# Block sums of the down projection on the SyncE queue, and the weight sums at the head of each gather

## The chip, the cores and the metric

The program runs on 1 core of one Trainium2 chip. The metric is the device time of one execution in microseconds. The kernel before takes 2833.14 us (median of three runs, 2828.41 to 2834.55). Engines are named as the profile names them: PE (TensorE), DVE (VectorE), ACT (ScalarE), POOL (GpSimd), SP (SyncE, which only issues DMAs here).

## The reference

The program is one transformer block followed by a second, hybrid layer. Only the feed-forward part of the first block is touched. In float32:

```python
h = rms_norm(x, norm_mlp[i]) * (1 + sc_f) + sh_f
x = x + g_f * (jnp.square(jax.nn.relu(h @ w_mlp_in[i])) @ w_mlp_out[i])
```

h is 1024 x 1024, w_mlp_in 1024 x 4096, w_mlp_out 4096 x 1024. Attention, the modulation before it, and the second layer (pooling, a recurrent mixer, routed experts) are the same instructions in both kernels.

## The kernel before

The feed-forward part is `stage_out_mlp`. It has an up phase (h @ w_mlp_in, relu, square) and a down phase (hidden @ w_mlp_out). Both use a 7-product scheme for 2 x 2 block products: seven products of sums of blocks instead of eight products of blocks, with DVE making the sums.

**Up phase.** 32 pairs (16 pairs of hidden column tiles, twice, for the two halves of the tokens; n counts them, `FPAIRS` is 16). The products of a pair are m1, m5, m6, m7, m2, m4, m3, each of 8 recorded matmuls, in a ring of 8 PSUM banks. A pair needs 1024 KB of weights (`pair_weights(n)`, in one of two buffers) and four sums of them (`sums_of(n)`, four DVE operations). `gather(n)` is DVE's work on a pair's products: u2, u3, u4, c22, c11, c21, c12, each an addition that frees a bank. Product m6 of pair n+1 goes into the bank that c22 of pair n frees. m5 of a pair waits for the first of its four sums.

**Weight blocks of the down phase.** The down phase uses the scheme twice over (7 outer times 7 inner products), so w_mlp_out is turned during the up phase into 49 sums for each block and kept in the DRAM tensor `t_rows`. There are `SUBS` = 16 such blocks. A block is read into `xres` (1024 KB), DVE makes its sums in four steps of two operations (`sub_sums(s, n)`), and 3136 KB go back to `t_rows`. The four steps stand between the additions of `gather`. The position of each is counted in slots: slot 7n + i is the i-th place in the gather of pair n, and the steps of block s begin at slot `made_from(s)` = 18 + 49s/4 and take four slots in a row. There is one buffer: the next block is read only after the store of the last one has landed. In the kernel before POOL issues all of this: four DMAs for the load, seven for the store (L1431 to L1435).

**SP's queue.** SP issues its DMAs in program order, and a wait in it holds back everything behind it. In the up phase it issues the pair weights, from pair 17 on the store of each pair's hidden tiles (`hidden_store`, 512 KB), and near the end the return of the residual (`x_back`: 8 loads of 512 KB into `xres`, after the last store of a block). `pair_weights(n)` waits until PE is done with pair n-2.

**Down phase.** 14 passes (7 outer products for each half of the tokens) of 8 quads. A quad needs 896 KB of `t_rows`, in a ring of four buffers (`down_sums_in`). The hidden tiles of the second half of the tokens come back from DRAM in passes 5 to 7 (`hidden_load`, 16 DMAs of 512 KB). In the last pass PE also turns eight groups of the residual (`turn_residual`), each through the same PSUM bank, which ACT must have copied out before the next one.

Of the kernel before, what the change touches and what calls it, by code (L numbers as in the profile page):

```python
# [1030 lines left out]

def stage_out_mlp(nc, main, tail, early, w1, w2, w_head, t_rows, hid_rows, x_rows, sub_in, sub_out, xres, ada_acc, b_ada, cols, modc, gates, ones, ident):

# [8 lines left out]
    with Scope(nc, "mlp") as s:  # L1042
# [56 lines left out]
        summed, tokens, whole, copied, ended = (s.sem(n) for n in "summed tokens whole copied ended".split())  # L1099
        clamped, parked, sub_made = (s.sem(n) for n in "clamped parked sub_made".split())  # L1100
        hid_out, hid_in, x_back = [s.sem("hid_out0"), s.sem("hid_out1")], [s.sem("hid_in0"), s.sem("hid_in1")], s.sem("x_back")
# [53 lines left out]
        def made_from(s):  # L1155
            return 18 + 49 * s // 4

        sub_steps = {made_from(s) + n: (s, n) for s in range(SUBS) for n in range(4)}

        def quad_done(eng, g, j):  # L1160
# [16 lines left out]
        def operand_there(eng, g):  # L1177
            h, name = g // HALF_PASSES, OUTER[g % HALF_PASSES]
            if name in ("m5", "m6", "m7", "m3"):
                eng.wait_ge(side_made, side_at(h, name))  # L1180
            elif h:
                eng.wait_ge(hid_in[0 if name == "m1" else 1], 16 * QUADS)
            else:
                eng.wait_ge(squared, 4 * FPAIRS)
# [5 lines left out]
        with nc.Block() as block:  # L1190
            @block.sync
            def _(sp):
                def pair_weights(n):
# [5 lines left out]
                    sp.dma_start(w1s[:, n % 2, :, :], w1[n % FPAIRS]).then_inc(w1_in[n % 2], 16)  # L1199

                def hidden_store(n):
                    sp.wait_ge(squared, 4 * n + 4)
                    sp.dma_start(hid_rows[n - FPAIRS], staged[:, n % 2, :]).then_inc(hid_out[n % 2], 16)

                def down_sums_in(n):
                    g, j = n // QUADS, n % QUADS
                    if n < RING:
                        sp.wait_ge(sub_out, 7 * 16 * SUBS)
                        sp.wait_ge(up, 7 * (2 * FPAIRS - 1 if n < 2 else 2 * FPAIRS))
                        sp.wait_ge(summed, 4 * (2 * FPAIRS - 1 if n < 2 else 2 * FPAIRS))  # L1210
                    if n == 3:
                        for out in hid_out:
                            sp.wait_ge(out, 8 * FPAIRS)
                    if n >= RING:
                        quad_done(sp, (n - RING) // QUADS, (n - RING) % QUADS)
                    sp.dma_start(ring[n % RING][:, 0:14 * P], t_rows[IN_PLACE[OUTER[g % HALF_PASSES]], j].rearrange("p c n -> p (c n)")
                                 ).then_inc(t_in[n % RING], 16)

                def hidden_load(o, j):
                    sp.wait_ge(side_made, side_at(0, "m7" if o == 0 else "m3"))  # L1220
                    sp.dma_start(main[:, j, 2 * o * NB:(2 * o + 2) * NB], hid_rows[2 * j + o]).then_inc(hid_in[o], 16)

# [7 lines left out]
                for n in range(2 * FPAIRS):  # L1230
                    if 1 <= n < 2 * FPAIRS - 1:
                        pair_weights(n + 1)
                    if n > FPAIRS:
                        hidden_store(n - 1)
                    if n == made_from(SUBS - 1) // 7 + 2:
                        sp.wait_ge(sub_out, 7 * 16 * SUBS)
                        for t in range(TT):
                            sp.dma_start(xres[:, t, :], x_rows[t * P:(t + 1) * P, :]).then_inc(x_back, 16)
                    if n == 2 * FPAIRS - 1:
                        down_sums_in(0)  # L1240
                        down_sums_in(1)
# [3 lines left out]
                for n in range(RING, PASSES * QUADS):  # L1245
                    down_sums_in(n)
                    if 5 * QUADS + 6 <= n < 6 * QUADS + 6:
                        hidden_load(0, n - 5 * QUADS - 6)
                    if 6 * QUADS + 6 <= n < 7 * QUADS + 6:
                        hidden_load(1, n - 6 * QUADS - 6)  # L1250
                    if n == 13 * QUADS + RING - 1:
# [7 lines left out]
            def _(pe):  # L1259
# [120 lines left out]
                def down_pass(g):  # L1380
# [13 lines left out]
                    for j in range(2, QUADS - 2):  # L1394
                        for name in PRODUCTS:
                            down_product(g, j, name)
                            if g == PASSES - 1 and name in ("m5", "m2"):
                                turn_residual(2 * j - 4 + ("m5", "m2").index(name))
                    for name in PRODUCTS:
# [120 lines left out]
            def _(dve):  # L1520
# [39 lines left out]
                def sub_sums(s, n):  # L1560
# [5 lines left out]
                    if n == 0:  # L1566
                        dve.wait_ge(sub_in, 64 * s + 64)
                        if s:
                            dve.wait_ge(sub_out, 7 * 16 * s)
                        nc.vector.tensor_tensor(outer[0], sub_12, b11, ALU.subtract).then_inc(sub_made, 1)  # L1570
# [16 lines left out]
                def gather(n, j, next_tokens):  # L1587
# [54 lines left out]
                def side_sums(g):  # L1642
                    h, name = g // HALF_PASSES, OUTER[g % HALF_PASSES]
                    X, Y = by_side
                    if name == "m5":
                        if h:
                            dve.wait_ge(hid_in[0], 16 * QUADS)
                            dve.wait_ge(hid_in[1], 16 * QUADS)
                            dve.wait_ge(whole, 7 * (g - HALF_PASSES + 3))
# [1964 lines left out]
def first_program(nc, A, scope, xres, f_rows, t_rows, hid_rows, x_rows, consts):  # L3614
# [17 lines left out]
    early = scope.sb("early", [P, 8 * NB])  # L3632
    stage_out_mlp(nc, main, tail, early[:], A["w1"], A["w2"], A["w_head"], t_rows, hid_rows, x_rows, scope.sem("sub_in"), scope.sem("sub_out"), xres, ada_acc, A["b_ada"], cols, modc, gates, ones, ident)
    return main, tail, early[:], gates, norm[:]
# [157 lines left out]
```

## Time and profile before

| | |
|---|---|
| median of 3 runs | 2833.14 us |
| profiled execution | 2834.55 us, span 2832.8 us |
| PE busy | 2610.9 us, 92% of the span |
| DVE busy | 1636.2 us, 58% |
| ACT busy | 873.5 us, 31% |
| POOL busy | 399.9 us, 14% |

The span is what the profiler recorded from the first to the last instruction. The up phase lies between 742 and 1248 us of it, the down phase between 1248 and 1619 us. The stage before and the one behind are not touched.

### The profile page before, as it was taken

The numbers are of one execution on the slowest core, as the hardware profiler recorded it, in microseconds if no ns is written. First come the engines' busy times: TensorE is split into PE (matmuls) and PEld (weight loads), VectorE is DVE, ScalarE is ACT, GpSimd is POOL, SyncE is SP. The second block draws the span as 40 slices with busy tenths as digits, with TensorE's granted clock in tenths as the row PEclk, the third lists the DMA queues.
The fourth block names the chain that finished last, engine by engine and source line by source line (L and its number), as shares of the span: only waits on it lengthen the run. The fifth ranks groups of instructions, "written<-read, shape, count | busy, mean of one in ns | idle before, by whom it ended". The sixth has DMA issues, their size and how long they took to land. (4 is left out here: it accounts for less than half of the span.)

```text
span 2832.8 us, 55797 instructions
## 1 busy us (share of the span) xinstructions
PE 2610.9 (92%) x22330; PEld 1884.3 (67%) x22330; DVE 1636.2 (58%) x4094; ACT 873.5 (31%) x2171; POOL 399.9 (14%) x587
## 2 busy tenths in 40 slices
PE   6999999999988778689999999999999899999996
PEld 4888856654677666578878747777777755544443
DVE  5443278875564655446636437888888856522225
ACT  3111056541322221211100125666666610200002
POOL 0000033310022211200000000111111100453312
PEclk9999999999999889899999999999999999999998
DMA  5010144330356566688898640010000020699995
GB/s 240 31 60 31 37 156 144 127 105 1 119 206 234 195 234 234 243 302 299 322 355 298 252 187 15 17 28 28 11 21 28 18 109 38 225 396 399 400 379 200
DMA packets 129044, 476.08 MB, mean 168 GB/s; under 512 B 13200, under 2 KB 22928, under 8 KB 119840
## 3 DMA queue, kind: packets, MB, share of 16 engines
q1 hardware_dynamic: 106464, 379.84, 36.2%
q0 software_dynamic: 22336, 92.82, 8.8%
q8 instruction: 174, 2.85, 0.4%
q14 instruction: 70, 0.57, 0.1%
HBM read 375.55 MB, written 97.06 MB: 167 GB/s over the span
## 5 line engine op out<-in xcount | busy, mean ns | idle before, releaser
L2194 PE MATMUL mixing_ps<-all_main,pre_ws 64*64 64x256 f32 x3072 | 247.7, 378 | 0.0
L3281 PE MATMUL ex_ps<-all_main,ex_xT 128*128 128x512 f32 x496 | 223.4, 593 | 3.2 <-DVE ex_xT L3439 2.1
L1321 PE MATMUL mlp_ps<-all_tail,mlp_w2s 128*128 128x256 f32 x512 | 134.6, 423 | 77.0 <-issue 76.9
L1321 PEld LDWEIGHTS mlp_ps<-all_tail,mlp_w2s 128*128 128x128 f32 x512 | 109.3, 216 | 99.2 <-issue 78.4
L3281 PEld LDWEIGHTS ex_ps<-all_main,ex_xT 128*128 128x128 f32 x496 | 91.6, 190 | 108.0 <-issue 102.1
L1503 ACT ACTIVATE all_gates<-all_gates 128x256 f32<-128x256 f32 x128 | 52.6, 411 | 338.9 <-DVE all_gates L1558 338.7
L2194 PEld LDWEIGHTS mixing_ps<-all_main,pre_ws 64*64 64x64 f32 x3072 | 133.7, 134 | 19.7 <-issue 0.5
L254 PE MATMUL qkv_ps<-qkv_wq,h_hT 128*128 128x256 f32 x576 | 133.2, 383 | 2.9 <-DVE h_hT L547 2.9
L1321 PE MATMUL mlp_ps<-all_main,all_early 128*128 128x256 f32 x512 | 123.0, 384 | 4.2 <-DMA all_early<-in_w 3.7
L1363 PE MATMUL mlp_ps<-mlp_w2s 128*128 128x256 f32 x448 | 125.7, 382 | 0.0
L254 PEld LDWEIGHTS qkv_ps<-qkv_wq,h_hT 128*128 128x128 f32 x576 | 110.6, 192 | 19.4 <-issue 4.1
L1321 PE MATMUL mlp_ps<-all_main,mlp_w2s 128*128 128x256 f32 x512 | 123.0, 384 | 0.0
L1363 PE MATMUL mlp_ps<-mlp_w2s,all_main 128*128 128x256 f32 x336 | 98.2, 387 | 17.7 <-DMA mlp_w2s<-t_rows 17.5
L3231 POOL DMA_INDIRECT all_main<-h_rows,ex_idx x112 | 106.6, 951 | 49.3 <-issue 27.0
L1321 PEld LDWEIGHTS mlp_ps<-all_main,all_early 128*128 128x128 f32 x512 | 97.9, 192 | 19.1 <-DMA all_early<-in_w 4.0
L1635 DVE TENSOR_TENSOR mlp_w2s<-all_main 128x512 f32<-128x512 f32 x28 | 19.3, 691 | 157.7 <-PE mlp_ps L1363 139.7
L1321 PEld LDWEIGHTS mlp_ps<-all_main,mlp_w2s 128*128 128x128 f32 x512 | 99.1, 194 | 14.1
L2616 DVE STREAM_TRANSPOSE all_tail<-all_tail 64x128 f32<-64x128 f32 (+1 forms) x336 | 100.4, 304 | 9.3
L2889 PE MATMUL mixing_ps<-all_main 128*128 128x512 f32 x224 | 102.2, 600 | 0.7 <-PEq L2126 0.7
L2458 ACT COPY all_tail<-mixing_ps 128x256 f32<-128x256 f32 (+2 forms) x264 | 86.2, 347 | 38.1 <-PE mixing_ps L2296 34.4
L1363 PEld LDWEIGHTS mlp_ps<-mlp_w2s 128*128 128x128 f32 x448 | 85.9, 192 | 11.9
L1570 DVE TENSOR_TENSOR all_xres<-all_xres 128x512 f32<-128x512 f32 x16 | 11.1, 692 | 143.2 <-DMA all_xres<-in_w 143.2
(515 smaller groups left out, 5710.6 us busy)
## 6 DMA issues: line engine op xcount, KB each, us to landing
all_main<-in_w_gu SPq DMA_DIRECT2D x31, 2048.0 KB, 14.2
t_rows<-all_xres POOLq DMA_DIRECT2D x112, 448.0 KB, 7.0
mlp_w2s<-t_rows SPq DMA_DIRECT2D x56, 896.0 KB, 6.4
all_early<-in_w SPq DMA_DIRECT2D x32, 1024.0 KB, 6.6
all_early<-t_rows SPq DMA_DIRECT2D x28, 896.0 KB, 6.2
all_tail<-t_rows SPq DMA_DIRECT2D x28, 896.0 KB, 5.5
att_wa<-in_w_ada SPq DMA_DIRECT2D x32, 512.0 KB, 4.0
all_xres<-in_w POOLq DMA_DIRECT2D x64, 256.0 KB, 4.0
```

Of the source, the lines that this page charges most:

```text
L254: last = nc.tensor.matmul(ps[:, bank_of[c, i, name], 0:HN], lhsT=weights(k), rhs=moving(k), start=k == 0, stop=k == HK - 1)
L1321: last = nc.tensor.matmul(ps[:, bank(n, name), 0:QB], lhsT=weights(k), rhs=moving(k), start=k == 0, stop=k == HK - 1)
L1363: last = nc.tensor.matmul(ps[:, PRODUCTS.index(name), 0:QB].rearrange("p (c t) -> p c t", c=2), lhsT=lhsT, rhs=rhs, start=j == 0, stop=j = ...
L1503: nc.scalar.activation(corner[name], corner[name], ACT.Relu).then_inc(clamped, 1)
L1570: nc.vector.tensor_tensor(outer[0], sub_12, b11, ALU.subtract).then_inc(sub_made, 1)
L1635: nc.vector.tensor_tensor(s1, x21, x22, ALU.add).then_inc(in_made, 1)
L2194: last = nc.tensor.matmul(ps[heads(m), banks[half], 0:UT], lhsT=ws[heads(half), n, k, heads(m)], rhs=columns(k, heads(half)), start=(k == ...
L2458: nc.scalar.copy(dst, src).then_inc(steps.sem, 1)
L2616: ins_of(*args, **kw).then_inc(dve_w.sem, 1)
L2889: last = nc.tensor.matmul(ps[:, 2 * (t % 2) + n, :], lhsT=mixT[:, k, t * P:(t + 1) * P], rhs=ws[:, k, n * NB:(n + 1) * NB], start=(k == 0) ...
L3231: nc.gpsimd.indirect_dma_start(out=xg[:, n, a * QD:(a + 1) * QD], out_offset=None, in_=h_quarters, in_offset=bass.IndirectOffsetOnAxis(ap= ...
L3281: last = nc.tensor.matmul(pg[:, n % 2, :], lhsT=(xT[:, n % 2, :] if x is None else x)[:, k * P:(k + 1) * P], rhs=gu[n][:, k, :], start=(k ...
```

## The change

Four things. The loads and stores of the weight blocks move from POOL to SP, one DMA for a store, two for a load, at slots `made_from(s)` + 5 and `made_from(s-1)` + 8 of SP's own loop over the pairs. `sums_of(n+1)` moves from behind c22 to the head of `gather(n)`. The hidden tiles come back in two DMAs of 4096 KB instead of 16. The two turned groups of the residual in each quad of the last pass stand together at the quad's end.

```diff
         sub_steps = {made_from(s) + n: (s, n) for s in range(SUBS) for n in range(4)}
+        sub_stores = {made_from(s) + 5: s for s in range(SUBS)}
+        sub_loads = {made_from(s - 1) + 8 if s else 10: s for s in range(SUBS)}
...
+                def sub_load(s):
+                    if s:
+                        sp.wait_ge(sub_out, 16 * s)
+                    else:
+                        sp.wait_ge(parked, 16 * TT)
+                    sp.dma_start(sub_all[:, 0:3, 0:4, :], w2[s // 2, s % 2, :, 0:3]).then_inc(sub_in, 16)
+                    sp.dma_start(sub_12, w2[s // 2, s % 2, :, 3]).then_inc(sub_in, 16)
+
+                def sub_store(s):
+                    sp.wait_ge(sub_made, 8 * s + 8)
+                    sp.dma_start(t_rows[:, s // 2, :, s % 2, :].rearrange("o p n -> p o n"),
+                                 sub_all[:, :, 1:8, :].rearrange("p o i n -> p o (i n)")).then_inc(sub_out, 16)
...
-                def hidden_load(o, j):
+                def hidden_load(o):
                     sp.wait_ge(side_made, side_at(0, "m7" if o == 0 else "m3"))
-                    sp.dma_start(main[:, j, 2 * o * NB:(2 * o + 2) * NB], hid_rows[2 * j + o]).then_inc(hid_in[o], 16)
+                    sp.dma_start(main[:, :, 2 * o * NB:(2 * o + 2) * NB],
+                                 hid_rows.rearrange("(j o) p c -> o p j c", o=2)[o]).then_inc(hid_in[o], 16)
...
-                    if n > FPAIRS:
-                        hidden_store(n - 1)
-                    if n == made_from(SUBS - 1) // 7 + 2:
-                        sp.wait_ge(sub_out, 7 * 16 * SUBS)
-                        for t in range(TT):
-                            sp.dma_start(xres[:, t, :], x_rows[t * P:(t + 1) * P, :]).then_inc(x_back, 16)
+                    for i in range(7):
+                        at = 7 * n + i
+                        if at in sub_stores:
+                            sub_store(sub_stores[at])
+                        if at in sub_loads:
+                            sub_load(sub_loads[at])
+                        if i == 3 and n > FPAIRS:
+                            hidden_store(n - 1)
+                        if at == made_from(SUBS - 1) + 6:
+                            sp.wait_ge(sub_out, 16 * SUBS)
+                            for t in range(TT):
+                                sp.dma_start(xres[:, t, :], x_rows[t * P:(t + 1) * P, :]).then_inc(x_back, 16)
...
-                    if 5 * QUADS + 6 <= n < 6 * QUADS + 6:
-                        hidden_load(0, n - 5 * QUADS - 6)
-                    if 6 * QUADS + 6 <= n < 7 * QUADS + 6:
-                        hidden_load(1, n - 6 * QUADS - 6)
+                    if n == 5 * QUADS + RING - 1:
+                        hidden_load(0)
+                    if n == 6 * QUADS + RING - 1:
+                        hidden_load(1)
...
                             down_product(g, j, name)
-                            if g == PASSES - 1 and name in ("m5", "m2"):
-                                turn_residual(2 * j - 4 + ("m5", "m2").index(name))
+                        if g == PASSES - 1:
+                            turn_residual(2 * j - 4)
+                            turn_residual(2 * j - 3)
...
-            @block.gpsimd
-            def _(pool):
-                pool.wait_ge(parked, 16 * TT)
-                for s in range(SUBS):
-                    if s:
-                        pool.wait_ge(sub_out, 7 * 16 * s)
-                    for o in range(3):
-                        pool.dma_start(sub_all[:, o, 0:4, :], w2[s // 2, s % 2, :, o]).then_inc(sub_in, 16)
-                    pool.dma_start(sub_12, w2[s // 2, s % 2, :, 3]).then_inc(sub_in, 16)
-                    pool.wait_ge(sub_made, 8 * s + 8)
-                    for o in range(7):
-                        pool.dma_start(t_rows[o, s // 2, :, s % 2, :], sub_all[:, o, 1:8, :].rearrange("p i n -> p (i n)")).then_inc(sub_out, 16)
...
                     add(n, "c22", corner["c22"], "m5", u3)
-                    if n + 1 < 2 * FPAIRS:
-                        every(sums_of(n + 1))
                     between(4)
...
-                        if n + 1 == 2 * FPAIRS:
+                        if n + 1 < 2 * FPAIRS:
+                            every(sums_of(n + 1))
+                        else:
                             inner_sums(0, 0)
```

SP's instructions at the start of the up phase, before: `all_early<-in_w` (L1199) is a pair's weights, `x_rows<-all_xres` the parking of the residual. The row with x17 runs on to the first `hidden_store`.

```order
L1199 DMA all_early<-in_w 128x2048 x2
L1229 DMA x_rows<-all_xres 128x1024 x8
L1199 DMA all_early<-in_w 128x2048 x17
L1203 DMA hid_rows<-mlp_w2s 128x1024
```

The same place in the changed kernel: L1201 is a pair's weights, L1208 and L1209 are the load of a block, L1213 its store.

```order
L1201 DMA all_early<-in_w 128x2048 x2
L1245 DMA x_rows<-all_xres 128x1024 x8
L1201 DMA all_early<-in_w 128x2048
L1208 DMA all_xres<-in_w 128x3x512
L1209 DMA all_xres<-in_w 128x512
L1201 DMA all_early<-in_w 128x2048 x2
L1213 DMA t_rows<-all_xres 128x7x896
L1208 DMA all_xres<-in_w 128x3x512
L1209 DMA all_xres<-in_w 128x512
L1201 DMA all_early<-in_w 128x2048 x2
L1213 DMA t_rows<-all_xres 128x7x896
```

Block loads and stores now stand between the pair weights, and the load of the next block, with its wait for the store, stands ahead of the next pair's weights.

SP at the end of the up phase in the changed kernel: L1218 is `hidden_store`, L1260 the return of the residual.

```order
L1201 DMA all_early<-in_w 128x2048
L1213 DMA t_rows<-all_xres 128x7x896
L1218 DMA hid_rows<-mlp_w2s 128x1024
L1260 DMA all_xres<-x_rows 128x1024 x8
L1201 DMA all_early<-in_w 128x2048
L1218 DMA hid_rows<-mlp_w2s 128x1024 x2
```

The last pair's weights now stand behind the return of the residual; before they stood ahead of it.

DVE around the first block, before: L1528 to L1533 are the four weight sums of pair 3, L1570 to L1585 the block's sums, L1558 the additions of gather.

```order
L1528 TENSOR_TENSOR mlp_w2s<-all_early 128x512
L1530 TENSOR_TENSOR mlp_w2s<-mlp_w2s,all_early 128x512
L1531 TENSOR_TENSOR mlp_w2s<-all_early 128x512
L1533 TENSOR_TENSOR mlp_w2s<-all_early,mlp_w2s 128x512
L1570 TENSOR_TENSOR all_xres<-all_xres 128x512
L1571 TENSOR_TENSOR all_xres<-all_xres 128x512
L1558 TENSOR_TENSOR all_gates<-mlp_ps,mlp_spare 128x256
L1574 TENSOR_TENSOR all_xres<-all_xres 128x512
L1576 TENSOR_TENSOR all_xres<-all_xres 128x512
L1558 TENSOR_TENSOR all_gates<-mlp_ps,mlp_small 128x256
L1579 TENSOR_TENSOR all_xres<-all_xres 128x7x128
L1580 TENSOR_TENSOR all_xres<-all_xres 128x7x128
```

The end of the same block in the changed kernel: L1589 to L1595 are its last two steps, L1538 to L1543 the weight sums of pair 4, L1568 the additions.

```order
L1589 TENSOR_TENSOR all_xres<-all_xres 128x7x128
L1590 TENSOR_TENSOR all_xres<-all_xres 128x7x128
L1568 TENSOR_TENSOR all_gates<-mlp_ps,mlp_small 128x256
L1538 TENSOR_TENSOR mlp_w2s<-all_early 128x512
L1540 TENSOR_TENSOR mlp_w2s<-mlp_w2s,all_early 128x512
L1541 TENSOR_TENSOR mlp_w2s<-all_early 128x512
L1543 TENSOR_TENSOR mlp_w2s<-all_early,mlp_w2s 128x512
L1593 TENSOR_TENSOR all_xres<-all_xres 128x7x128
L1595 TENSOR_TENSOR all_xres<-all_xres 128x7x128
L1568 TENSOR_TENSOR mlp_small<-mlp_ps,mlp_spare 128x256
```

The weight sums of pair 4, which wait for that pair's weights, now stand ahead of the block's last step and ahead of the first addition of pair 3.

## Rows read from the trace of the kernel before

**Rows 1.** Waits from 742 to 1248 us: who, for whom, total, times, longest

```profile
DVE all_xres L1570 <- DMA all_xres<-in_w: 143.2, 15, 15.1
POOL all_xres L1431 <- DMA t_rows<-all_xres: 140.6, 15, 12.3
PE mlp_ps L1321 <- issue: 76.9, 11, 12.4
```

**Rows 2.** Timeline of POOL: first store, next load, last store; start, duration

```profile
792.06 3.72 POOL L1435 DMA_DIRECT2D t_rows<-all_xres  x7 [20.63 <-DVE all_xres L1585]
803.34 1.60 POOL L1431 DMA_DIRECT2D all_xres<-in_w  x3 [7.55 <-DMA t_rows<-all_xres]
...
1221.56 3.73 POOL L1435 DMA_DIRECT2D t_rows<-all_xres  x7 [12.30 <-DVE all_xres L1585]
```

**Rows 3.** Timeline from 771 to 792 us, all engines

```profile
780.23 1.89 PE L1321 MATMUL mlp_ps<-all_main,all_early 128*128 128x256 f32 x8
781.50 0.68 DVE L1528 TENSOR_TENSOR mlp_w2s<-all_early 128x512 f32<-128x512 f32 x1
781.95 1.89 PE L1321 MATMUL mlp_ps<-all_tail,all_early 128*128 128x256 f32 x8
784.03 0.68 DVE L1570 TENSOR_TENSOR all_xres<-all_xres 128x512 f32<-128x512 f32 x1
...
791.74 0.42 DVE L1558 TENSOR_TENSOR mlp_small<-mlp_ps,mlp_spare 128x256 f32<-128x256 f32 x1
```

**Rows 4.** L1199 at 785.6 us (1024 KB, nothing else in flight)

```profile
DMA to landing us min/median/max: 4.7/4.7/4.7
```

**Rows 5.** L228, three issues at 149 to 247 us (2048 KB each, alone)

```profile
DMA to landing us min/median/max: 7.6/7.6/7.7
```

**Rows 6.** L1238 (8 x 512 KB): all issues on SP, then the last one's landing

```profile
1237.03 3.95 SPq L1238 DMA_DIRECT2D all_xres<-x_rows  x8
...
DMA to landing us min/median/max: 10.1/10.1/10.1
```

**Rows 7.** L1216 issued at 1242.4 us (896 KB) behind them

```profile
DMA to landing us min/median/max: 13.9/13.9/13.9
```

**Rows 8.** Windows: last columns PEclk, DMA share, GB/s

```profile
875.00:890.00 15.00, 15.00 (x70) 13.22 (x71) 6.78 (x14) 3.51 (x10) 4.40 (x9) 1.00 0.94 353
```

**Rows 9.** Timeline of PE, start of the down phase

```profile
1254.24 1.19 PE L1363 MATMUL mlp_ps<-mlp_w2s,all_main 128*128 128x256 f32 x2 [7.91 <-DMA mlp_w2s<-t_rows]
1258.18 1.06 PE L1363 MATMUL mlp_ps<-all_early,mlp_w2s 128*128 128x256 f32 x2
```

**Rows 10.** Timeline of SP: end of passes 0 and 4 to 8

```profile
1281.68 0.32 SPq L1216 DMA_DIRECT2D all_tail<-t_rows  x1
...
1380.60 0.32 SPq L1216 DMA_DIRECT2D all_tail<-t_rows  x1
1387.07 1.69 SPq L1216 DMA_DIRECT2D all_early<-t_rows  x1
...
1406.42 0.32 SPq L1216 DMA_DIRECT2D all_tail<-t_rows  x1
1437.58 0.32 SPq L1216 DMA_DIRECT2D all_tail<-t_rows  x1
1464.91 0.32 SPq L1216 DMA_DIRECT2D all_tail<-t_rows  x1
1489.08 0.32 SPq L1216 DMA_DIRECT2D all_tail<-t_rows  x1
```

**Rows 11.** Timeline of the last pass

```profile
1596.97 0.60 PE L1377 MATMUL mlp_ps<-all_ident,all_xres 128*128 128x128 f32 x4
1597.40 0.60 PE L1363 MATMUL mlp_ps<-all_tail,all_main 128*128 128x256 f32 x2
1597.60 0.58 ACT L1511 COPY all_main<-mlp_ps 128x512 f32<-128x512 f32 x1 [1.15 <-PE mlp_ps L1377]
1603.83 0.70 PE L1363 MATMUL mlp_ps<-mlp_w2s,all_main 128*128 128x256 f32 x2 [1.50 <-DMA mlp_w2s<-t_rows]
```

More of the change, by code:

```diff
@@ L1029, in finish_pass, with stage_out_mlp @@
     return done[0]
-def stage_out_mlp(nc, main, tail, early, w1, w2, w_head, t_rows, hid_rows, x_rows, sub_in, sub_out, xres, ada_acc, b_ada, cols, modc, gates, ones, ident):
+def stage_out_mlp(nc, main, tail, early, w1, w2, w_head, t_rows, hid_rows, x_rows, xres, ada_acc, b_ada, cols, modc, gates, ones, ident):
     HK = KT // 2
@@ L1099, in stage_out_mlp @@
         summed, tokens, whole, copied, ended = (s.sem(n) for n in "summed tokens whole copied ended".split())
-        clamped, parked, sub_made = (s.sem(n) for n in "clamped parked sub_made".split())
+        clamped, parked, sub_in, sub_made, sub_out = (s.sem(n) for n in "clamped parked sub_in sub_made sub_out".split())
         hid_out, hid_in, x_back = [s.sem("hid_out0"), s.sem("hid_out1")], [s.sem("hid_in0"), s.sem("hid_in1")], s.sem("x_back")
@@ L1181, in operand_there @@
             elif h:
-                eng.wait_ge(hid_in[0 if name == "m1" else 1], 16 * QUADS)
+                eng.wait_ge(hid_in[0 if name == "m1" else 1], 16)
             else:
@@ L1232, in _ @@
                         pair_weights(n + 1)
-                    if n > FPAIRS:
-                        hidden_store(n - 1)
-                    if n == made_from(SUBS - 1) // 7 + 2:
-                        sp.wait_ge(sub_out, 7 * 16 * SUBS)
-                        for t in range(TT):
-                            sp.dma_start(xres[:, t, :], x_rows[t * P:(t + 1) * P, :]).then_inc(x_back, 16)
+                    for i in range(7):
[7 more added lines that the diff above has]
+                        if at == made_from(SUBS - 1) + 6:
+                            sp.wait_ge(sub_out, 16 * SUBS)
+                            for t in range(TT):
+                                sp.dma_start(xres[:, t, :], x_rows[t * P:(t + 1) * P, :]).then_inc(x_back, 16)
                     if n == 2 * FPAIRS - 1:
@@ L1566, in sub_sums @@
                     if n == 0:
-                        dve.wait_ge(sub_in, 64 * s + 64)
+                        dve.wait_ge(sub_in, 32 * s + 32)
                         if s:
-                            dve.wait_ge(sub_out, 7 * 16 * s)
+                            dve.wait_ge(sub_out, 16 * s)
                         nc.vector.tensor_tensor(outer[0], sub_12, b11, ALU.subtract).then_inc(sub_made, 1)
@@ L1646, in side_sums @@
                         if h:
-                            dve.wait_ge(hid_in[0], 16 * QUADS)
-                            dve.wait_ge(hid_in[1], 16 * QUADS)
+                            dve.wait_ge(hid_in[0], 16)
+                            dve.wait_ge(hid_in[1], 16)
                             dve.wait_ge(whole, 7 * (g - HALF_PASSES + 3))
@@ L3632, in first_program @@
     early = scope.sb("early", [P, 8 * NB])
-    stage_out_mlp(nc, main, tail, early[:], A["w1"], A["w2"], A["w_head"], t_rows, hid_rows, x_rows, scope.sem("sub_in"), scope.sem("sub_out"), xres, ada_acc, A["b_ada"], cols, modc, gates, ones, ident)
+    stage_out_mlp(nc, main, tail, early[:], A["w1"], A["w2"], A["w_head"], t_rows, hid_rows, x_rows, xres, ada_acc, A["b_ada"], cols, modc, gates, ones, ident)
     return main, tail, early[:], gates, norm[:]
```

## The prediction

> **What bounds the kernel now.** I read the page first: PE is busy 92% of the span, so a stall of PE is lost and nothing else is, unless it causes one. The waits from 742 to 1248 us show the stall: PE stood 76.9 us with no releaser that the profile names, and in the same stretch DVE stood 143.2 us for the loads of the weight blocks and POOL 140.6 us for their stores to land [rows 1]. The timeline says how they hang together. DVE works in order, so while a block's first sum waits for its load, the additions of gather that free the banks wait too, and PE fills its banks and stops. There is one buffer, so the 16 blocks form a chain: load, four steps of sums, store, and the next load only when the store has landed. The first store is issued at 792.06, the last at 1221.56 [rows 2]: 15 links of 28.6 us. PE needs 12.1 us for a pair (7 products, each 1.72 us behind the last [rows 3]), and a block is due every 12.25 slots, that is every 21.1 us. So the chain of blocks bounds the up phase, not PE. The question is what one link costs in the changed kernel.
>
> **Prices of transfers.** On SP alone, 1024 KB land 4.7 us after issue [rows 4] and 2048 KB after 7.6 [rows 5]: 1.8 us and 2.9 us for each 1024 KB. A store of 3136 KB in one DMA is then 1.8 + 3.06 x 2.9 = 10.7 us. Today it takes 11.3 from the first of seven issues to the next load [rows 2], and 13.1 as a mean: POOL's wait of 140.6 in rows 1 over 15, and 3.7 for the issues. What stands behind others in SP's queue waits for them: the eight loads of the residual begin at 1237.03, the last is issued some 3.5 us later and takes 10.1 [rows 6], so 4096 KB end at 1250.6, 13.6 us after the first; the 896 KB issued at 1242.4 land only after 13.9 [rows 7], at 1256.3. That is the row that speaks against this change. Today a pair's weights share the DMA engines with the stores of another queue. In the changed kernel they stand behind them.
>
> The Trainium skill states the same (page "DMA: Bandwidth & Descriptors", section "Queues, rings and completion order"): each DMA engine goes round between the queues that have work, and takes one queue's descriptors in ring order. By that rule a small transfer beside a large one on another queue gets half the engines at once, and behind it on the same queue nothing until it is through. Rows 6 and 7 agree for this queue.
>
> **One link, walked.** Z is the issue of a store. It lands at Z + 10.7. SP, which waits for this, then issues the next block's load and behind it the weights of a pair that is due; the pair lands like one of 2048 KB, at Z + 18.3. At the head of the next gather DVE now waits for those weights, then makes four weight sums (2.5 us, 781.50 to 784.03 [rows 3]; with start-up 2.6), and only then the additions and the block's steps. The four steps with three additions between them take 7.7 us (784.03 to 791.74 [rows 3]), an addition some 0.35. The places repeat every four blocks (49 slots, 7 pairs). The first kind: 18.3 + 2.6 + two additions 0.7 + 7.7 = 29.3. The second, whose block begins at slot 0 of the pair: 28.6. The third, where the weights stand between store and load, needs one more pair's weights in mid block: load and weights land at 16.5 and 19.4, and DVE gets to 28.3. In the fourth, DVE waits until 18.3, makes its sums (20.9), four additions (22.3), three steps (27.9), four more weight sums (30.5) and the last step: 32.7. The mean is 29.7, 1.1 more than now, x 15 = +16 us. Bounds: at the rate of the loads behind the 4096 KB (896 KB in 2.1 us, from 1254.24, where PE gets the first quad [rows 9], to 1256.3, where the second lands [rows 7]; 2.4 for 1024 KB) a link is 5.06 x 0.5 = 2.5 shorter, 27.2, so -21. If the 512 KB of hidden tiles, which now stand in this queue from pair 17 on, delay every link of the second half by 1.75 x 1.45 us, it is another +20, so +36. The stretch with the busiest engines moves 353 GB/s at a share of 0.94 [rows 8], and 2.9 us for 1024 KB is 362 GB/s: I take the middle value, +16.
>
> **Before the first store.** gather(3) now begins with the sums of pair 4, whose weights are issued when PE ends pair 2 (785.6, the issue of rows 4): landed at 790.3, sums until 792.9, the block's last step 2.2. Store at 795.1 instead of 791.8: +3.3.
>
> **After the last store.** Today the down phase starts at 1254.24 [rows 9], Z + 32.7. In the changed kernel SP waits for the store (10.7), issues the return of the residual (13.6), and behind it the weights of pair 31 (2.9): Z + 27.2. PE is through with pair 30 by Z + 15 and stands 12 us; then 12.1 us for pair 31 and 2.5 for PE's clock. The latter from rows 9: after the stall of 7.91 us two matmuls take 1.06 instead of 0.59, for about 4 us. So Z + 41.8, +9.1. The first quads of the down phase have landed by then, so the slow start of pass 0 goes: it took 27.4 us (1254.24 to 1281.68), a regular pass 24.2 (1464.91 to 1489.08) [rows 9, 10], -3.2. Together +5.9, between 0 and +15.
>
> **Hidden tiles.** Today passes 5, 6, 7 take 25.8, 31.2 and 27.3 us [rows 10], 11.8 over three regular ones. In the changed kernel 4096 KB are issued right behind two quads at 1381: 5888 KB until about 1381 + 1.8 + 16.7 = 1399.5 in SP's order, at 2.9 for 1024 KB. The quad issued at 1387.07 comes behind, at about 1402, and PE wants it two quads of 3.0 us later, at 1393.1: 8.9 us of stall; at the faster rate 5.6. I take 6.3, since this stretch only reads as rows 7 and 9 do. Twice 6.3 and twice 2 for the clock is 16.6; pass 7 is then clean. +4.8, between -4 and +12.
>
> **Turned groups.** The second group of a quad now waits for ACT's copy of the first: the copy ends at 1598.2, PE is free at 1597.4 [rows 11], 0.9 us with the signal, four times 3.6. The wait of 1.5 for a quad [rows 11] covers some: +2, between 0 and +3.6.
>
> **The sum.** 3.3 + 16 + 5.9 + 4.8 + 2 = +32. The profiled execution took 2834.55 us, so 2866.6; it lay 1.4 above the median, so 2865 us.
>
> **Rivals.**
> The first ends on the other side, faster: the queue does not hold the small transfer back. Landing is a matter of each DMA engine, and if load and weights both land 4.7 us after issue and the trains run at the rate of rows 7, a link is 29.7 - 2.9 - 2.5 = 24.3 at the best and 26.8 without the second. At 26.8 the up phase gains 27 us, the other terms cost 16, and the kernel takes 2822 us; at 24.3, 2784. It decides from a link of 27.5 down. For it: a store of one DMA saves six of seven issues, which together take 3.72 us [rows 2]. Against it: rows 6 and 7.
> The second is no change: links of 27.2 (the fast rate), the other terms at +16, so -5 and 2828. For it: rows 7 and 9 show that rate. Against it: rows 8, where the up phase, which writes too, stays under.
> The third is slower than forecast: hidden stores, weights and blocks all in one order, and SP blocked at the wait for a store while PE wants weights, so links of 31 and more and a low clock after each stall: +36 + 3 + 15 + 12 + 4, 2903 us. For it: PE's half speed after the stall in rows 9.
> A fourth, that one DMA of a store runs on fewer DMA engines than seven did and so the change doesn't do what it says: its partition dimension of 128 stands first on both sides as in rows 4 and 5, where 2048 KB moved at full rate. It would double the store, and the time would be over 2950. 0.02.
>
> The Trainium skill ("DMA: Bandwidth & Descriptors", section "Issuing engine by pattern") calls the path from SP generally faster than that from GpSimd. Taken alone it speaks for the first rival. The means of 13.1 today and 10.7 from rows 4 and 5 agree with it, for the store by itself.
>
> **Chances.** Forecast with its own range 2845 to 2890: 0.66. First rival 0.12, second 0.13, third 0.07, fourth 0.02. The range that should hold 8 in 10 reaches over the second rival and up to the third: 2824 to 2892. What a measurement here can tell from no change is 0.2%, 5.7 us. Faster by more: 0.13 (the first rival and a little of the second). Within: 0.09. Slower: 0.78.
>
> **What would show it.** The stores' issues on SP stand 29 to 30 us apart, with every fourth distance the longest. DVE's waits move from the blocks' loads to the pair weights at the head of gather. PE waits for the weights of pair 31 some 12 us and for the first quads nothing. Passes 5 and 6 each have one wait of 5 to 8 us, pass 7 none. The forecast is wrong if the stores stand less than 27.5 us apart, or the weights issued behind a load land under 5 us.

## The result, and the profile after

The changed kernel takes 2875.56 us (median of 4 runs, 2875.38 to 2876.66) against 2832.81 before: a ratio of 1.0154, 95% interval 1.0137 to 1.0172, or +42.8 us. Forecast were 2865 and +32, with 2845 to 2890 as the forecast's own range. The kernel became slower, as forecast, and its time lies in that range; two terms of the sum were too small.

The page of the changed kernel, its line of busy times:

```profile
PE 2613.7 (91%) x22330; PEld 1890.7 (66%) x22330; DVE 1636.3 (57%) x4094; ACT 871.7 (30%) x2171; POOL 305.5 (11%) x411
```

PE and DVE do the same work as before (2610.9 and 1636.2 us); what was added is waiting. The waits of the up phase, from 742 to 1300 us, in the changed kernel (who, for whom, total, times, longest), which answer to [rows 1]:

```profile
DVE mlp_w2s L1538 <- DMA all_early<-in_w: 250.4, 18, 24.7
PE mlp_ps L1343 <- DMA all_early<-in_w: 73.7, 14, 16.1
PE mlp_ps L1343 <- DVE all_gates L1568: 43.7, 12, 8.8
```

The kernel before has one wait of DVE for pair weights in the same view, from 742 to 1248 us:

```profile
DVE mlp_w2s L1528 <- DMA all_early<-in_w: 8.6, 1, 8.6
```

Before, DVE stood 143.2 us for the blocks and 8.6 for weights. Now it stands 250.4 us for pair weights, at the head of gather, and the view puts no wait down to a block's load any more. PE stands 73.7 us for the same weights and 43.7 us for additions that DVE could not make because it stood there.

The timeline of SP in the changed kernel shows one link (block store L1213, block load L1208 and L1209, pair weights L1201) and the last store, to be held against [rows 2]:

```profile
796.30 0.38 SPq L1213 DMA_DIRECT2D t_rows<-all_xres  x1
805.69 0.38 SPq L1208 DMA_DIRECT2D all_xres<-in_w  x1
806.11 0.49 SPq L1209 DMA_DIRECT2D all_xres<-in_w  x1
...
1242.43 0.38 SPq L1213 DMA_DIRECT2D t_rows<-all_xres  x1
```

Fifteen links from 796.30 to 1242.43 are 29.7 us each. The store itself is faster than on POOL: the 16 issues of L1213 land 9.4 to 11.2 us after their issue, with a median of 10.1:

```profile
DMA to landing us min/median/max: 9.4/10.1/11.2
```

The store is only a part of a link. Cut where the block's load has landed, the mean link comes apart in two halves (issues and landings of all transfers in the traces; the third row is experiment 1 below):

| | store issued to next load landed | load landed to next store issued | link |
|---|---|---|---|
| before | 19.8 | 8.8 | 28.6 |
| changed kernel | 15.8 | 14.0 | 29.7 |
| changed kernel, weight sums behind c22 | 15.7 | 9.8 | 25.5 |

The transfers became 4 us faster a link, and DVE's half became 5 us slower.

The whole of the touched part, from the issue of pair 1's weights (745.69 before, 740.17 after) to SP's first DMA of the next stage (1619.83 and 1657.77), by stage:

| | before | after | measured | forecast |
|---|---|---|---|---|
| pair 1's weights to first block store | 46.4 | 56.1 | +9.8 | +3.3 |
| 15 links | 429.5 | 446.1 | +16.6 | +16 |
| last store to start of the down phase | 32.7 | 41.7 | +9.0 | +9.1 |
| pass 0 | 27.4 | 25.7 | -1.8 | -3.2 |
| passes 1 to 4 | 98.9 | 98.5 | -0.4 | 0 |
| passes 5 to 7 | 84.3 | 93.1 | +8.7 | +4.8 |
| passes 8 to 12 | 122.9 | 122.9 | 0 | 0 |
| last pass and end | 32.1 | 33.6 | +1.5 | +2 |

The sum is +43.5 us, near the +42.8 of the medians. Between the two profiled executions (2834.55 and 2869.83 us) the difference is only 35.3 us: the untouched stages were shorter in the second, by 5.5 us ahead of this part (740.17 against 745.69) and by 2.6 behind it. Single executions differ in the touched part too. Experiments 3, 4 and 7 below have nearly the same up phase as the changed kernel, and their 15 links take 452.5, 446.1 and 449.9 us against its 446.1, so a few microseconds in this table can be chance.

### The profile page after: what moved, and what is told of

It reads as the page before. It is cut to its first block and busy times, and to the rows that moved or that the text cites. A ratio compares the mean times of both kernels' runs of the same rounds, so it can differ in the third digit from the quotient of the medians.

```text
span 2868.1 us, 55655 instructions
## 1 busy us (share of the span) xinstructions
PE 2613.7 (91%) x22330; PEld 1890.7 (66%) x22330; DVE 1636.3 (57%) x4094; ACT 871.7 (30%) x2171; POOL 305.5 (11%) x411
## 5 line engine op out<-in xcount | busy, mean ns | idle before, releaser
L1343 PE MATMUL mlp_ps<-all_main,all_early 128*128 128x256 f32 x512 | 141.4, 425 | 90.0 <-DMA all_early<-in_w 73.7
L1343 PEld LDWEIGHTS mlp_ps<-all_main,all_early 128*128 128x128 f32 x512 | 107.4, 213 | 112.7 <-DMA all_early<-in_w 79.3
L1538 DVE TENSOR_TENSOR mlp_w2s<-all_early 128x512 f32<-128x512 f32 x32 | 22.0, 688 | 250.4 <-DMA all_early<-in_w 250.4
L1343 PE MATMUL mlp_ps<-all_tail,mlp_w2s 128*128 128x256 f32 x512 | 131.2, 411 | 27.4 <-DVE all_gates L1568 27.4
L1343 PEld LDWEIGHTS mlp_ps<-all_tail,mlp_w2s 128*128 128x128 f32 x512 | 106.9, 211 | 48.3 <-issue 29.1
L1385 PE MATMUL mlp_ps<-mlp_w2s 128*128 128x256 f32 x448 | 126.2, 385 | 0.0
L1385 PE MATMUL mlp_ps<-mlp_w2s,all_main 128*128 128x256 f32 x336 | 97.3, 385 | 19.3 <-DMA mlp_w2s<-t_rows 19.1
L2468 ACT COPY all_tail<-mixing_ps 128x256 f32<-128x256 f32 (+2 forms) x264 | 86.2, 347 | 37.3 <-PE mixing_ps L2306 33.6
## 6 DMA issues: line engine op xcount, KB each, us to landing
t_rows<-all_xres SPq DMA_DIRECT2D x16, 3136.0 KB, 10.1
```

Source lines behind the costliest of these rows:

```text
L1343: last = nc.tensor.matmul(ps[:, bank(n, name), 0:QB], lhsT=weights(k), rhs=moving(k), start=k == 0, stop=k == HK - 1)
L1385: last = nc.tensor.matmul(ps[:, PRODUCTS.index(name), 0:QB].rearrange("p (c t) -> p c t", c=2), lhsT=lhsT, rhs=rhs, start=j == 0, stop=j = ...
L1538: yield nc.vector.tensor_tensor(S[0], A21, A22, ALU.add).then_inc(summed, 1)
L2468: nc.scalar.copy(dst, src).then_inc(steps.sem, 1)
```

## The experiments

The theory: SP's order makes the pair weights late, and the new place of the weight sums turns every late weight into a stop of gather and of the chain of blocks. The rivals were that one of the two alone is the loss. All ratios are against the kernel before, run beside each.

### 1. Weight sums back behind c22

```diff
                     add(n, "c22", corner["c22"], "m5", u3)
+                    if n + 1 < 2 * FPAIRS:
+                        every(sums_of(n + 1))
...
-                        if n + 1 < 2 * FPAIRS:
-                            every(sums_of(n + 1))
-                        else:
+                        if n + 1 == 2 * FPAIRS:
                             inner_sums(0, 0)
```

> The changed kernel with one part undone: the four weight sums of pair n+1 stand behind c22 again, not at the head of gather. All else as in the changed kernel (blocks on SP, SP's order). Theory (the loss comes from two parts together: SP's order makes the pair weights late, and only at the head of gather do late weights hold back the additions and the blocks' sums): links of the blocks fall from 29.7 us to about 25.3 (store lands Z + 10.1, load Z + 15, four steps with the sums among them 10.3), so some 66 us less than the changed kernel, about 2810 us, faster than the kernel before; the start term of 9.8 us goes too. Rival (SP's order alone is the loss, the place of the sums is indifferent): links stay at 29 to 30, 2870 to 2876 us.

Measured: 2800.35 us, ratio 0.9892 (0.9872 to 0.9912), 75 us less than the changed kernel and faster than the kernel before. The waits from 740 to 1215 us in this kernel:

```profile
DVE mlp_w2s L1538 <- DMA all_early<-in_w: 70.3, 11, 17.3
PE mlp_ps L1343 <- DMA all_early<-in_w: 43.7, 12, 13.3
DVE all_xres L1580 <- DMA all_xres<-in_w: 43.4, 9, 9.0
```

DVE's waits for weights fall from 250.4 to 70.3 us, though SP's order is the same. The stores run from 788.14 to 1169.92, links of 25.5 us where 25.3 was expected; the first store comes 47.7 us after pair 1's weights, against 56.1 in the changed kernel. The links give 64.3 us and the start 8.5, together 73 of the 75. The table of the two halves above shows where: the transfers take as long as in the changed kernel (15.7 against 15.8 us), and DVE's half falls from 14.0 to 9.8. That SP's order alone is the loss is refuted.

### 2. The kernel before with the sums alone moved

The diff is the last two pieces of the change and nothing else.

> The kernel before with one part of the change alone: the four weight sums of pair n+1 at the head of gather. Blocks stay on POOL. Theory: the weights are issued freely and land 5 to 7 us after the issue, so the waits at the head of gather mostly fit into the slack of the banks; the start costs 9.8 us as in the changed kernel (sums of pair 2 wait for weights behind the parked residual), links stay near 28.6 to 29. 2840 to 2850 us. Rival (the place of the sums alone is the loss, whatever the queue): links of 29.7 and the start, 2860 us or more.

Measured: 2842.25 us, ratio 1.0039 (1.0025 to 1.0053), +11.7, as the theory had it. The place alone costs little while the blocks stand in another queue than the weights. Its links are 29.2 us (794.96 to 1233.11), and its start costs 7.1 us (53.5 against 46.4) where 9.8 was expected. DVE's waits for weights and PE's for DVE in this kernel, from 735 to 1290 us:

```profile
PE mlp_ps L1321 <- DVE all_gates L1558: 90.2, 22, 10.2
DVE mlp_w2s L1528 <- DMA all_early<-in_w: 56.2, 7, 14.4
```

DVE stands 56.2 us at the head of gather here, 250.4 in the changed kernel. So the two parts are not a sum. With the blocks on POOL the new place of the sums costs 11.7 us (this experiment); with the blocks on SP it costs 75 (the changed kernel against experiment 1). And the queue gains as long as the sums stand behind c22: -30.2 us in experiment 1, which also has the slower down phase, and -42 in experiment 6, which has not. What the place costs depends on the queue. The queue and the place together, with nothing else of the change, were not run.

### 3. The down phase as before

```diff
+                def hidden_load(o, j):
+                    sp.dma_start(main[:, j, 2 * o * NB:(2 * o + 2) * NB], hid_rows[2 * j + o]).then_inc(hid_in[o], 16)
...
+                            if g == PASSES - 1 and name in ("m5", "m2"):
+                                turn_residual(2 * j - 4 + ("m5", "m2").index(name))
```

> The changed kernel with the down phase as before: the hidden tiles come back in 16 DMAs of 512 KB and the turned groups stand apart. Theory: passes 5 to 7 fall from 93.0 us to the 84.3 of before and the last pass loses 1.5 us, so about 10 us less than the changed kernel, 2865 us. Rival (the wait is only moved, since the DMA engines are full there in any case): passes 5 to 7 stay over 90 us, 2872 to 2876 us.

Measured: 2864.93 us, ratio 1.0113 (1.0096 to 1.0130), 10.6 less than the changed kernel. Passes 5 to 7 take 85.1 us in this trace (1415.02 to 1500.15), against 93.1. The waits that went, as the changed kernel has them from 1284 to 1660 us (L1385 a quad's products, L1399 the turned groups):

```profile
PE mlp_ps L1385 <- DMA mlp_w2s<-t_rows: 19.1, 6, 8.2
PE mlp_ps L1399 <- ACT all_main L1521: 2.7, 4, 0.7
```

The two long ones stand in passes 5 and 6, the timeline of PE in the changed kernel:

```profile
1428.99 1.22 PE L1385 MATMUL mlp_ps<-mlp_w2s,all_main 128*128 128x256 f32 x2 [8.21 <-DMA mlp_w2s<-t_rows]
...
1462.70 1.22 PE L1385 MATMUL mlp_ps<-mlp_w2s,all_main 128*128 128x256 f32 x2 [7.88 <-DMA mlp_w2s<-t_rows]
```

Each is the wait for a quad that stands behind 4096 KB (issued at 1409.14 and 1443.17). In this experiment no wait for a quad is longer than 2.8 us. The four waits for ACT's copy are 0.7 us each, where 0.9 was forecast.

### 4. The return of the residual behind the last weights

```diff
-                        if at == made_from(SUBS - 1) + 6:
...
+                    if n == made_from(SUBS - 1) // 7 + 2:
...
```

> The changed kernel with the return of the residual at its old place in SP's order, behind the last pair's weights. Theory: PE's wait of 16.1 us for the weights of pair 31 goes, the wait of 8 us for the first quads of the down phase comes back and pass 0 is slow again, so 7 us less than the changed kernel, 2868 us. Rival (the weights of pair 31 would be late behind the store anyway): no more than 2 us, 2874 us.

Measured: 2863.59 us, ratio 1.0110 (1.0093 to 1.0126), 12.0 less than the changed kernel, more than the 7 expected. The changed kernel at the end of the up phase, timeline of DVE and PE (first sums and first products of pair 31, then the start of the down phase):

```profile
1269.05 0.69 DVE L1538 TENSOR_TENSOR mlp_w2s<-all_early 128x512 f32<-128x512 f32 x1 [24.66 <-DMA all_early<-in_w]
1269.07 3.78 PE L1343 MATMUL mlp_ps<-all_main,all_early 128*128 128x256 f32 x8 [16.12 <-DMA all_early<-in_w]
...
1284.09 0.59 PE L1385 MATMUL mlp_ps<-mlp_w2s,all_main 128*128 128x256 f32 x2
```

And this kernel, timeline of PE, where the last store is issued at 1240.10:

```profile
1271.44 0.67 PE L1385 MATMUL mlp_ps<-mlp_w2s,all_main 128*128 128x256 f32 x2 [2.26 <-DMA mlp_w2s<-t_rows]
```

From the last store to the down phase it takes 31.3 us instead of 41.7. Its pass 0 is slower (1271.44 to 1300.79, 29.4 against 25.7), so these two stages give 6.7, close to the 7 of the theory. The rest of the 12.0 is not explained; single executions of this kernel differ by as much (2860.2 to 2867.1).

### 5. POOL with one DMA for a store

```diff
-                    for o in range(7):
-                        pool.dma_start(t_rows[o, s // 2, :, s % 2, :], sub_all[:, o, 1:8, :].rearrange("p i n -> p (i n)")).then_inc(sub_out, 16)
+                    pool.dma_start(t_rows[:, s // 2, :, s % 2, :].rearrange("o p n -> p o n"),
+                                   sub_all[:, :, 1:8, :].rearrange("p o i n -> p o (i n)")).then_inc(sub_out, 16)
...
```

> The kernel before with only the shape of the blocks' transfers changed: POOL still issues them, but one DMA for a store instead of seven and two for a load instead of four. Sums behind c22, down phase and residual as before. Theory (the gain of the path in the changed kernel is the number of DMAs, 13.1 us from store to next load against 10.1): links fall from 28.6 to 26 or 27, 2800 to 2815 us. Rival (POOL's path is slower whatever the number of DMAs): links stay over 28, 2825 to 2833 us.

Measured: 2822.94 us, ratio 0.9968 (0.9949 to 0.9987), 10 runs, 8 us less than the kernel before beside it. It lies between the two: links of 27.9 us (786.86 to 1204.77). Its waits from 735 to 1290 us (L1430 is the next load, L1433 the store):

```profile
POOL all_xres L1430 <- DMA t_rows<-all_xres: 166.7, 14, 14.2
POOL all_xres L1430 <- issue: 10.4, 1, 10.4
```

A store's issue takes POOL 0.96 us in this trace, so from store to next load it is (166.7 + 10.4) / 15 + 0.96 = 12.8 us. With seven DMAs it was 13.1, and on SP 10.2. So the number of DMAs explains about a tenth of what SP's path gains in the store, and the queue the rest.

What the queue does can be read from the kernel before. Two of its stores and the loads behind them, timeline of POOL:

```profile
1080.01 3.73 POOL L1435 DMA_DIRECT2D t_rows<-all_xres  x7 [11.79 <-DVE all_xres L1585]
1090.48 1.60 POOL L1431 DMA_DIRECT2D all_xres<-in_w  x3 [6.73 <-DMA t_rows<-all_xres]
...
1135.31 3.73 POOL L1435 DMA_DIRECT2D t_rows<-all_xres  x7 [14.04 <-DVE all_xres L1585]
1151.13 1.60 POOL L1431 DMA_DIRECT2D all_xres<-in_w  x3 [12.09 <-DMA t_rows<-all_xres]
```

Beside the first, SP had only one `hidden_store` of 512 KB in flight, issued at 1085.33: 10.5 us from store to next load. Beside the second it had two pairs' weights, issued at 1134.45 and 1147.80, and two hidden stores: 15.8 us. Over all 16 stores, the 12 that had pair weights in flight beside them landed after 13.7 us in the mean, the 4 others after 10.9. The same stores on SP in the changed kernel, where the weights stand in their queue, took 10.1.

### 6. Only the move to SP is left

The diffs of experiments 1, 3 and 4 together.

> The changed kernel with three parts undone at once: weight sums behind c22, return of the residual behind the last pair's weights, down phase as before. What is left of the change is the move of the blocks to SP. Theory: the single undoings add, 2875.6 - 75 - 12 - 10.6 = 2778 us. Rival (the residual's place costs only where the weights are waited for at the head of gather, and some of the gains are the same microseconds): 2785 to 2795 us.

Measured: 2788.72 us, ratio 0.9855 (0.9818 to 0.9891): 87 us under the changed kernel and 42 under the kernel before. The 42 are the new queue together with its fewer DMAs, which by experiment 5 are worth 8 on POOL. The single gains (75, 10.6, 12) sum to 98, so the additive theory was 11 us too low and the time lies in the rival's range. Whether those 11 us are shared or lie in the spread is not shown. Links are 25.7 us. No arrangement tried is clearly faster; experiments 9 and 10 come out the same.

### 7. The sums of pair 2 alone behind c22

```diff
                         if n + 1 < 2 * FPAIRS:
-                            every(sums_of(n + 1))
+                            if n != 1:
+                                every(sums_of(n + 1))
...
```

For n = 1 the call stands behind c22 instead.

> The changed kernel, except that in the gather of pair 1 alone the weight sums of pair 2 stand behind c22 as before. Theory (the start term of 9.8 us, where 3.3 was forecast, is these sums: they wait for weights behind the parked residual and hold back the additions, so PE stands 8.8 us before pair 2): the first store comes 4 to 6.5 us earlier against the first weights' issue, 2870 us. Rival (that wait is the weights' own lateness, and PE would stand for them anyway): no more than 1 us, 2875 us.

Measured: 2869.55 us, ratio 1.0127 (1.0094 to 1.0160), 6.0 less than the changed kernel by the medians, but the intervals of the two overlap. The start of pair 2 on DVE and PE, changed kernel:

```profile
766.87 0.69 DVE L1538 TENSOR_TENSOR mlp_w2s<-all_early 128x512 f32<-128x512 f32 x1 [16.33 <-DMA all_early<-in_w]
771.10 3.75 PE L1343 MATMUL mlp_ps<-all_main,all_early 128*128 128x256 f32 x8 [8.80 <-DVE all_gates L1568]
```

And in this kernel:

```profile
769.59 3.78 PE L1343 MATMUL mlp_ps<-all_main,all_early 128*128 128x256 f32 x8 [4.60 <-DMA all_early<-in_w]
```

PE's wait is 4.6 instead of 8.8 us, and ends with the weights instead of with an addition. The first store comes 52.3 us after pair 1's weights (742.86 to 795.14) instead of 56.1, a little less than the 4 to 6.5 us of the theory. The rest of this execution shows no gain: its links are 30.0 us, and the whole took 2878.51.

### 8. Seven DMAs for a store, on SP

The kernel of experiment 1, with the loops `for o in range(7)` and `for o in range(3)` of POOL's old code in `sub_store` and `sub_load`.

> The changed kernel with the weight sums behind c22 (as in the first experiment, 2800 us), and with the blocks' transfers on SP split as on POOL before: seven DMAs for a store, four for a load. Theory (what POOL's path cost was its slow issues, 0.54 us each, not the number of DMAs): store to next load grows by 1 us at most, links 25.5 to 26.5, 2800 to 2815 us. Rival (the number of DMAs is what costs): store to next load 12 us or more, links over 27, 2825 us or more.

Measured: 2811.39 us, ratio 0.9928 (0.9903 to 0.9953), 11 more than experiment 1, within what the theory gave. The timeline of SP, first block (L1215 store, L1209 and L1210 load, L1201 weights):

```profile
786.97 6.02 SPq L1215 DMA_DIRECT2D t_rows<-all_xres  x7
796.34 1.28 SPq L1209 DMA_DIRECT2D all_xres<-in_w  x3
797.66 0.43 SPq L1210 DMA_DIRECT2D all_xres<-in_w  x1
```

From store to next load it takes 9.4 us here as with one DMA, and 10.2 as a mean against 10.0. Links grow by 0.8 to 26.3. The load needs 1.7 us of issues instead of 0.9, and from its first issue until all of it has landed it takes 6.4 us in the mean instead of 5.7, so most of what a link loses lies in the load.

### 9 and 10. Two attempts to go further

```diff
...
                         down_sums_in(0)
                         down_sums_in(1)
+                        for t in range(TT):
+                            sp.dma_start(xres[:, t, :], x_rows[t * P:(t + 1) * P, :]).then_inc(x_back, 16)
```

The loop's old place is gone.

> The kernel of the sixth experiment (blocks on SP, sums behind c22, down phase as before), with the return of the residual behind the loads of the first two quads of the down phase. Theory (its 4096 KB are what delays those quads): PE's wait at the start of the down phase, 3.8 us there, goes, and pass 0 takes 24.2 to 25 us instead of 28.3: 6 to 8 us less, 2781 us. Rival (the residual then delays quads 2 and 3 instead, which stand behind it): within 2 us of the sixth experiment.

Measured: 2789.12 us, ratio 0.9853 (0.9831 to 0.9875): nothing gained over experiment 6. The timeline of PE in pass 0:

```profile
1222.17 1.22 PE L1382 MATMUL mlp_ps<-all_tail,all_main 128*128 128x256 f32 x2 [8.39 <-DMA all_tail<-t_rows]
```

The first quads are there at once, and the third, behind the 4096 KB, is 8.4 us late. The down phase starts 2.5 us earlier after the last store than in experiment 6 (29.1 against 31.6), and pass 0 takes 34.3 us instead of 28.3, where 24.2 to 25 was expected. The rival had it.

```diff
-        sub_loads = {made_from(s - 1) + 8 if s else 10: s for s in range(SUBS)}
+        sub_loads = {made_from(s - 1) + 10 if s else 10: s for s in range(SUBS)}
```

> The kernel of the ninth experiment with the load of the next block two slots later in SP's order, so that in two of four cases the pair weights stand ahead of its wait for the store. Theory (weights that stand behind that wait are what PE still waits for, 37 us in the sixth experiment, and what delays the sums behind c22): weights land with the end of the store, the load some 3 us later; links fall by up to 1 us, 10 us less, about 2772 us. Rival (the load is the one that sets the link, and what is put ahead of it costs its 2.5 us): links grow by 1 us or more, 2795 us.

Measured: 2787.84 us, ratio 0.9848 (0.9825 to 0.9872). Links of 25.4 us against 25.8 in experiment 9; PE's wait for weights falls from 39.1 to 18.9 us, and its wait that the profile puts down to issue rises from 13.2 to 29.1, while DVE's for the blocks rises from 49.3 to 65.5:

```profile
DVE all_xres L1576 <- DMA all_xres<-in_w: 65.5, 12, 11.2
PE mlp_ps L1340 <- issue: 29.1, 8, 6.1
PE mlp_ps L1340 <- DMA all_early<-in_w: 18.9, 9, 3.8
```

What the weights gain is largely lost by the blocks. The 10 us of the theory were not there, nor the longer links of the rival.

## Why the prediction was right, and where it was not

**The chain of blocks bounds the up phase**: confirmed. All six kernels with links of 25.4 to 27.9 us are faster than the kernel before with its 28.6, all five with longer links are slower, and PE's own pace of 21.1 us was never reached. Experiment 1 ties the two in numbers: 64.3 us of links out of 75.

**The transfers.** A store was priced at 10.7 us and landed in 10.1. The pair of load and weights was priced at 7.6 from the load's issue. Of the pair issued at 834.6 and 835.6 us the weights landed 6.9 us after their own issue, 7.9 after the load's:

```profile
DMA to landing us min/median/max: 6.9/6.9/6.9
```

The ring order that the Trainium skill states ("DMA: Bandwidth & Descriptors", "Queues, rings and completion order") held here: experiment 9 moved 4096 KB from before one pair of quads to before the next, and PE's 8.4 us of wait stood at the third quad.

The forecast set 13.1 us for a store today against 10.7 on SP, and took the difference as that of the path, for the store by itself. Most of it goes with what was in flight beside the store: POOL's stores beside which no pair weights were in flight landed after 10.9 us (experiment 5).

**The link** was forecast at 29.7 us and is 29.7. That it fits so closely is partly luck. Its four kinds were walked as 29.3, 28.6, 28.3 and 32.7; the first eight are 28.4, 28.1, 27.4, 33.1, 28.2, 27.6, 30.0 and 32.1. The mean of those is 29.4 and of the last seven 30.2. The second half is longer by 0.8 us a link, not by the 2.5 of the upper bound; before, with the hidden stores on SP and the blocks on POOL, the same halves were 28.1 and 29.3 (792.06, 1016.68 and 1221.56), so a price of having them in one queue does not show. The walk had left them out and charged the store 0.6 too much, and the two nearly cancelled. Other executions with nearly the same up phase gave 29.7, 30.0 and 30.2.

**The start** is the term that was mis-sized: 3.3 forecast, 9.8 measured. The step looked at the sums of pair 4 in gather(3) alone. The same wait stands in gather(1), where pair 2's weights queue behind the parked residual. They were about as late before (landed 25.8 us after pair 1's weights were issued, 26.7 in the changed kernel), but then only pair 2 itself waited for them; now gather(1) does too. Experiment 7 takes 3.9 us of it away in its trace. With all sums behind c22 (experiment 1) the start is 47.7 us, only 1.3 over the 46.4 of before, so nearly all of the 9.8 comes from the place of the sums; how what experiment 7 leaves divides over the later pairs was not taken apart.

**The end of the up phase**: +9.1 forecast, +9.0 measured, with PE's wait of 16.1 us where 12 was forecast (PE was through with pair 30 at 1252.9, ten microseconds after the store and not fifteen). Counted from the issue of the last store, the weights came after 26.6 us where 27.2 was forecast. The price of the clock was right too: from 1269 to 1273 us, behind the wait, the granted clock was 0.50, the lower level of 1.2 GHz, and eight matmuls took 3.78 us instead of 1.89; pair 31 took 15.0 us where 14.6 was forecast. The slow start of pass 0 went only by half, -1.8 instead of -3.2.

**The hidden tiles** were the second mis-sized term: +4.8 forecast, +8.7 measured. The walk gave 8.9 us of stall at the price of 2.9 us for 1024 KB and 5.6 at the faster rate, and 6.3, near the faster one, was chosen for each of the two passes. 8.2 and 7.9 were measured, nearer to the first price. That there would be one such wait in pass 5, one in pass 6 and none of that size in pass 7 (0.7 us there) was right.

**The turned groups**: +2 forecast, +1.5 for the last pass and the end.

**The rivals.** The faster rival (small transfers not held back) falls with the landing above and experiment 9. Its links of 24.3 to 26.8 us do occur in experiments 1 and 6, but for another reason than it gives: the small transfers are still held back there (DVE stands 70.3 us for weights in experiment 1), only less depends on them. The forecast did not see that one part of the change is worth -42 us by itself (experiment 6), since it priced the queue and the place of the sums only together. The second rival, links of 27.2 at the faster rate, falls with the measured 29.7; the third, 31 us and more, is met by single links (33.1 and 32.1 among the first eight) and not by the mean. The fourth falls with the store, which landed in 10.1 us and not in twice 10.7.

**What stays open**: the rest of the difference between a store on POOL and one on SP. Of the 2.8 us by which the mean landing on POOL (12.98 us) lies over that on SP (10.15), about 2.1 go with the pair weights in flight beside it, and 0.7 are left when those stores are set aside; this is an estimate from 12 and 4 stores of one trace. In experiment 5 the same two means are 13.1 and 11.0 us, in experiment 2 they are closer, 11.9 and 11.1. No run took the weights away from beside a store and changed nothing else.

## What to carry to other kernels

Before a wait is moved to the head of an in-order engine's work, ask how late the awaited transfer can be in the worst place of the queue that carries it, since all that stands behind the wait is then as late. A large transfer and a small urgent one should not share one issuing queue in that order; where they must, put the consumer of the small one as late as its product allows. And price the parts of a change singly as well as together: here the queue with its fewer DMAs gained 42 us (experiment 6) and the place of the sums alone lost 12, but on the new queue that place cost 75, and the whole change lost 43.

## What the runs showed that was not expected

One queue for everything is not the loss it looked like: with all block transfers on SP, in the order of the changed kernel, the run is 30 us faster than with two queues, as long as DVE does not wait for the weights first. A store in the same queue as the weights is not slowed by them much (10.1 us in the mean); in another queue it shared with them and took 13.7.

Seven issues on SP for a store of 3136 KB occupy it for 6.0 us against 0.4 for one, and the next load can still begin after the same 9.4 us: SP waits for the store anyway. In experiment 8 the issue time was paid where something urgent stood behind it, at the load's four issues.
